# Gated recurrence: each head's norm finished inside the loop over heads, with sums on all partitions and no spreading matmuls

**Profiler page.** The page is one execution under the profiler, slowest core; times in us unless marked ns, Lnnn a source line. Parts: engine busy times, 40 slices in busy tenths (PEclk is TensorE's granted clock), DMA queues, the critical chain, the costliest instruction groups (busy, mean ns, idle before and its releaser), DMA issues. The chain is left out here.

```text
span 2133.4 us, 48800 instructions
## 1 busy us (share of the span) xinstructions
PE 1894.6 (89%) x17676; PEld 1617.7 (76%) x17676; DVE 1684.3 (79%) x3237; ACT 1269.1 (59%) x2610; POOL 592.2 (28%) x473
## 2 busy tenths in 40 slices
PE   1253889899999999999988898989999999999998
PEld 0242667788889888888856655778898898888887
DVE  8899568878888888889744545787788897887896
ACT  3542578656565555655689444876565655655654
POOL 6495057500001022223167301783000001221230
PEclk8555999999999999999999857999999999999999
DMA  2000434555555588889854204445555566888894
GB/s 88 26 1 2 134 112 152 171 180 178 175 170 210 185 297 303 302 282 324 280 188 147 70 5 165 135 144 191 169 182 169 182 211 216 296 301 280 310 329 169
DMA packets 107551, 396.32 MB, mean 186 GB/s; under 512 B 12976, under 2 KB 12976, under 8 KB 107056
## 3 DMA queue, kind: packets, MB, share of 16 engines
q1 hardware_dynamic: 88416, 318.37, 42.7%
q0 software_dynamic: 19024, 76.59, 11.5%
HBM read 388.72 MB, written 6.19 MB: 185 GB/s over the span
## 5 line engine op out<-in xcount | busy, mean ns | idle before, releaser
L229 ACT ACTIVATE wsp<-ring 128x512 f16<-128x512 f32 x1200 | 749.5, 629 | 627.0 <-PE ps L292 598.2
L290 PE MATMUL ps<-hs,wsp 128*128 128x256 f16 (+1 forms) x2672 | 739.5, 277 | 40.7 <-POOL wsp L240 28.7
L291 PE MATMUL ps<-hs,wsp 128*128 128x256 f16 (+1 forms) x2672 | 739.4, 277 | 0.0
L292 PE MATMUL ps<-hs,wsp 128*128 128x256 f16 (+1 forms) x2672 | 739.2, 277 | 0.0
L290 PE MATMUL ps<-hT,wsp 128*128 128x256 f16 x2048 | 558.3, 273 | 6.3 <-DVE hT L1791 6.3
L291 PE MATMUL ps<-hT,wsp 128*128 128x256 f16 x2048 | 558.2, 273 | 0.0
L292 PE MATMUL ps<-hT,wsp 128*128 128x256 f16 x2048 | 558.2, 273 | 0.0
L242 DVE SCALAR_TENSOR_TENSOR wsp<-ring,wsp 128x512 f16<-128x512 f32 x560 | 374.3, 689 | 135.3 <-ACT wsp L229 133.4
L249 DVE SCALAR_TENSOR_TENSOR wsp<-ring,wsp 128x1024 f16<-128x1024 f32 x216 | 264.1, 1224 | 103.2 <-ACT wsp L229 98.5
L290 PEld LDWEIGHTS ps<-hs,wsp 128*128 128x128 f16 x2672 | 262.1, 98 | 90.9 <-POOL wsp L240 34.4
L1550 POOL DMA_INDIRECT big<-in_rows,small x64 | 76.2, 1191 | 886.8 <-DVE small L1472 531.1
(11 more groups left out here) (301 smaller groups left out, 2128.8 us busy)
## 6 DMA issues: line engine op xcount, KB each, us to landing
ring<-in_v SPq DMA_DIRECT2D x256, 512.0 KB, 5.8
ring<-in_ub SPq DMA_DIRECT2D x216, 512.0 KB, 3.3
ring<-in_ua SPq DMA_DIRECT2D x40, 512.0 KB, 3.3
ring<-in_wq SPq DMA_DIRECT2D x32, 512.0 KB, 3.3
ring<-in_win SPq DMA_DIRECT2D x32, 512.0 KB, 3.2
ring<-in_glu SPq DMA_DIRECT2D x16, 512.0 KB, 3.6
big<-in_hgs POOLq DMA_DIRECT2D x1, 4096.0 KB, 13.5
ring<-in_wout SPq DMA_DIRECT2D x8, 512.0 KB, 3.3
```

Of the source, the lines that this page charges most:

```text
L229: nc.scalar.activation(wsp[:, k % 2, 0, cols], ring[:, k, cols], ACT.Copy, scale=scale).then_inc(hi_ready, 1)
L290: nc.tensor.matmul(out, w_hi, hi, start=start, stop=False, **kw)
L291: nc.tensor.matmul(out, w_hi, lo, start=False, stop=False, **kw)
L292: return nc.tensor.matmul(out, w_lo, hi, start=False, stop=stop, **kw)
```

**Old kernel.**

- median time: 2136.46 us
- profiled execution: 2135.13 us, span 2133.4 us
- busy share PE, DVE, ACT, POOL: 89%, 79%, 59%, 28%
- 1235 to 1284 us: busy PE, DVE, ACT: 49.00, 21.64, 24.32 us; granted clock 0.50
- 1284 to 1300 us: busy PE, DVE, ACT: 12.89, 10.00, 4.03 us; granted clock 0.50
- 1300 to 1320 us: busy PE, DVE, ACT: 19.96, 10.13, 9.29 us; granted clock 0.95
- reciprocal of 128x288 in the other norms (L408): 1953 ns
- Sqrt of 8x288 (L2018), with a table load of 1.28 us ahead: 0.49 us
- product of a head with its scale (L2135): 453 ns
- fp16 high half (L337) and low half (L340) of a head: 0.44 and 0.45 us
- sum with 128x128 ones in another norm (L370), granted clock near 1: 406 ns each of two matmuls, weight loads of 190 ns

**Computes.**

```python
def _hgrn2_mixer(h, S0, w_in, lb, norm_w, w_out):          # layer 1; 8 heads of 128
    proj = h @ w_in
    q, fz, iv, g = split(proj)                             # q = silu(q), k and logf from fz, v = iv
    ...
    o, S_last = _gla_chunked(q, k, v, logf, S0)
    o = o * lax.rsqrt(jnp.mean(o * o, axis=-1, keepdims=True) + RMS_EPS)   # per head and token
    o = o * norm_w * jax.nn.silu(g)
    out = o.reshape(nb, L, D_MODEL) @ w_out
    return out, S_last
```

**Modification.** The sums of squares use a full 128x128 matrix of ones, so every partition gets the sum, in one of two PSUM banks per head. Sqrt, reciprocal, product and the fp16 halves of a head are done inside the loop, two to four heads late, each on all 128 partitions; the spreading matmuls, their constants and the wait for them go away.

```diff
-        spread_h = bg(U * 7 + 2 * T, HH * P).rearrange("p (h m) -> p h m", h=HH)
+        std_h = [bg(U * 7 + 2 * T + T * k, T) for k in range(2)]
...
+            def root(h):
+                if h >= 2:
+                    act.wait_ge(hg_h, h - 1)
+                act.wait_ge(hg_ssq, h + 1)
+                nc.scalar.activation(std_h[h % 2], ps[:, 2 + h % 2, 0:T], ACT.Sqrt, bias=epsc[:, 0:1],
+                                     scale=1.0 / P).then_inc(hg_rs, 1)
+            def out_high(h):
+                act.wait_ge(hg_h, h + 1)
+                high_part(h).then_inc(hs_hi, 1)
...
             for h in range(HH):
                 if h + 1 < HH:
                     state_hi(h + 1)
+                if h >= 2:
+                    root(h - 2)
...
+                if h >= 3:
+                    out_high(h - 3)
                 if h == HH - 2:
                     for k in range(2):
                         split_hi(act, "wout", 0, k)
-            act.wait_ge(hg_ssq, HH)
-            nc.scalar.activation(rstd_h, ps[0:HH, 2, 0:T], ACT.Sqrt, bias=epsc[0:HH, 0:1],
-                                 scale=1.0 / P).then_inc(hg_rs, 1)
-            for c in range(KC):
-                act.wait_ge(hg_h, c + 1)
-                high_part(c).then_inc(hs_hi, 1)
+            root(HH - 2)
+            out_high(HH - 3)
+            root(HH - 1)
+            for h in (HH - 2, HH - 1):
+                out_high(h)
...
-            cnt.add(vv.memset(sum_h, 0.0))
-            cnt.link(vv.tensor_copy(spread_h[0:HH], ident[0:HH, 0:HH, None].to_broadcast([HH, HH, P])))
-            cnt.link(vv.memset(sum_h[:, HH - 1:HH], 1.0))
...
+            def out(h):
+                v.wait_ge(hg_rs, h + 1)
+                cnt.link(vv.reciprocal(std_h[h % 2], std_h[h % 2]))
+                v.wait_ge(hg_gate, h + 1)
+                tt(hT[:, h, :], h3(O_)[:, h, :], std_h[h % 2], ALU.mult).then_inc(hg_h, 1)
+            def out_low(h):
+                v.wait_ge(hs_hi, 3 * KC + h + 1)
+                low_part(h).then_inc(hs_lo, 1)
...
                 if h:
                     finish(h - 1)
+                if h >= 2:
+                    out(h - 2)
+                if h >= 4:
+                    out_low(h - 4)
             for k in range(2):
                 split_lo(v, "wout", 0, k)
+            out(HH - 2)
             finish(HH - 1)
-            v.wait_ge(hg_rs, 1)
-            vv.reciprocal(rstd_h, rstd_h).then_inc(hg_ri, 1)
-            v.wait_ge(hg_gate, HH)
-            for h in range(HH):
-                v.wait_ge(hg_bc, h + 1)
-                tt(hT[:, h, :], h3(O_)[:, h, :], ps[:, 4 + h % 4, 0:T], ALU.mult).then_inc(hg_h, 1)
-                if h:
-                    v.wait_ge(hs_hi, 3 * KC + h)
-                    low_part(h - 1).then_inc(hs_lo, 1)
-            v.wait_ge(hs_hi, 4 * KC)
-            low_part(KC - 1).then_inc(hs_lo, 1)
+            out(HH - 1)
+            for h in range(HH - 4, HH):
+                out_low(h)
...
             def square_sums(h):
+                if h >= 2:
+                    pe.wait_ge(hg_rs, h - 1)
                 pe.wait_ge(hg_sq, h + 1)
-                mm_(ps[0:HH, 2, 0:T], sum_h[:, HH - 1 - h:2 * HH - 1 - h], sq[h % 2],
-                    start=(h == 0), stop=(h == HH - 1)).then_inc(hg_ssq, 1)
+                mm_(ps[:, 2 + h % 2, 0:T], ones[:, :], sq[h % 2], start=True, stop=True).then_inc(hg_ssq, 1)
...
-            pe.wait_ge(hg_ri, 1)
             pe.wait_ge(hg_Ss, HH)
             pe.wait_ge(hg_oc, 2 * HH)
-            for h in range(HH):
-                if h >= 4:
-                    pe.wait_ge(hg_h, h - 3)
-                mm_(ps[:, 4 + h % 4, 0:T], spread_h[0:HH, h, :], rstd_h, start=True, stop=True).then_inc(hg_bc, 1)
-            pe.wait_ge(hg_h, HH)
+            pe.wait_ge(hg_rs, HH)
```

More of the change, by code:

```diff
@@ L1852, in build @@
         dec = small[:, 64:64 + 12 * HH].rearrange("p (h c) -> p h c", h=HH)
-        sum_h = small[:, 160:160 + 2 * HH - 1]
-        rstd_h = bg(U * 7 + 2 * T + HH * P, T)[0:HH, :]
         nwv = sb("nwv", [P, 1])
@@ L1890, in build @@
         hg_rs = sem("hg_rs")
-        hg_ri = sem("hg_rstd")
         hg_gate = sem("hg_gated")
-        hg_bc = sem("hg_rstd_spread")
         hg_h = sem("hg_h")
```

**After the run.** New time over old: 0.9954, so close to no change.

The changed kernel takes 2126.92 us (median of 5 runs, 2126.39 to 2127.22) against 2136.46 us before. The ratio is 0.9954, with a 95% interval of 0.9939 to 0.9968: faster by 9.5 us, 0.46%.

A forecast was written before the change was run, and what follows sets the result against it. TensorE was taken to bound the loop over heads, busy all 49 us at granted clock 0.50. 7.2 + 0.7 - 0.5 = 7.4 us gain, nearly all kept, gave 2129.5 us, range 2126.5 to 2133.

The forecast's parts named there:

- the new work fits in the gaps of the loop: In the loop over heads: 2.85 us more per head on VectorE fits its 4.48 us idle, ScalarE's additions its 4.16.
- The feared other side: In the loop: new work queued before the next state split delays TensorE about 1.2 us a head; 2138.5 us, slower 0.04.
- the one table load of ScalarE: In the loop: ScalarE's single table load falls in an idle gap; no separate size given.
- TensorE can start the projection 8.0 us earlier: After the loop: the projection starts at about 1288.9 us instead of 1296.87, after the last state add.
- a stall for head 7: In the projection: head 7's high half comes at about 1292.4 us, earlier matmuls end at 1291.8; costs some 0.7 us.
- the serial stretch: After the loop: 8.0 us earlier start less some 0.7 us of stall, net gain 7.2 us.
- The constants that are no longer made: Before the loop: dropping the constants saves 0.7 us on the state chain.
- the wider load of ones: In the loop, on TensorE: loading 128 columns of ones for the sums costs an allowed 0.5 us over the loop.

**Why the prediction held, and which of its steps failed.**

The main cause of the gain is that the norm's work per head moved from a serial stretch behind the loop into idle time of VectorE and ScalarE inside it. The stage meant below goes from the first matmul of the prompt's chunk states, ahead of the loop, to the second part of the output projection's first two blocks (the first part is 32 matmuls that read the high halves of the eight heads, the second part 16 that read the low halves). From the start of the last sums of squares to that second part it had been 19.57 us; it became 11.68. That is 7.89 of the 9.96 us by which the whole stage got shorter in the traces. With the products and the fp16 halves put back behind the loop, everything else as in the change, the stage became 5.67 us longer and the kernel took 2133.47 us; 2.08 of the 7.89 us stayed even so, and no run splits these between the spreading matmuls that are gone and the Sqrt and reciprocal that moved. The medians of the whole kernel moved by 9.5 us, from 2136.46 to 2126.92.

- **That the new work fits in the gaps of the loop: right.** The forecast was 2.85 us more per head on VectorE and about 0.94 on ScalarE, against 4.48 and 4.16 us of waiting. In a middle head VectorE's wait fell to 1.64 us, by 2.84. ScalarE's fell by 0.94 to 3.22, of which 2.80 now stand ahead of the Sqrt, waiting for the sums, and 0.42 ahead of the copy of the output. The heads did not move apart, and TensorE stayed busy for 49.00 of 49 us. The feared other side, each head's queue holding TensorE up by 1.2 us, did not occur. The wide reciprocal is free of extra cost: 1.93 to 1.95 us on 128 partitions, 1.94 on 8.
- **That the one table load of ScalarE falls into a gap: right.** It moved from 1281.00 us in the kernel before to 1230.46 in the change and took 1283 ns once; the Sqrt, Copy and Square that alternate after it cause no other. The Trainium skill (ScalarE activation tables: per-element evaluation and per-set limits, What a function is on this engine) states the same 1283 ns between two functions of different sets and no switch within one; the trace agrees.
- **That TensorE can start the projection 8.0 us earlier: right in mechanism, 0.35 us too much.** The order was as forecast: reciprocal and product of head 6, then the last state add, on which TensorE waits. From the end of the last sums to the projection's first matmul it took 3.30 us (1284.12 to 1287.42) in place of 11.15. Counted from the start of the last sums, it came 7.65 us earlier.
- **That a stall for head 7 takes back 0.7 us of this: wrong.** No matmul started late for head 7 (by the prediction's own times, 1291.8 and 1292.4 us, the stall was 0.6). The prediction had let the 14 matmuls of the first seven heads take 2.8 us, at 0.203 us each, the mean over the 32 matmuls of the kernel before. That mean mixes the two levels of the clock: before the granted clock rises in this part the matmuls start 0.24 us apart, after it 0.12. At a granted clock of 0.50 the 14 took 3.33 us (1287.42 to 1290.75, which TensorE's rows fill without a gap), so head 7's high half, made by 1290.62, was in time. The clock also rose some 4.5 us after the first matmul in place of 4.9, which made the first part 6.09 us in place of 6.33. So the serial stretch, sized at 7.2 us in all, gave 7.89.
- **The constants that are no longer made, sized at 0.7 us: too small.** The way to the loop got 1.41 us shorter. Putting the constants back as idle work cost 1.16 us there. The term had counted VectorE's busy time, and 0.72 of the 1.41 us is that. The other 0.69 came from the last chunk's 16 matmuls, which took 2.73 us in place of 3.42 (3.17 with the constants put back): the granted clock falls from 1.00 to 0.50 among them, 1.19 us after their start with the change and 0.42 before (0.70 with the constants put back).
- **That the wider load of ones costs TensorE 0.5 us over the loop: wrong in sign.** The loop got 0.66 us shorter. With wide sums alone in the kernel before it got 0.60 shorter (64.95 to 64.35). The 8-column stationary had kept the next head's weight load from starting before the sums ended (0.96 us of idle loader); the 128-column one let it start 0.47 us ahead of its matmul. The prediction had priced the pair of sums alone and not the load behind it. The Trainium skill (TensorEngine Tiling (Array Packing), Key Properties) says that changing the tiling mode drains TensorE, and under Available Configurations it lists 128x32 among the modes. A load that waits for the sums to end fits that, but no run here shows in which mode the narrow matmul ran, so why the load waited stays open.

The sum by the prediction was 7.4 us for the stage, the traces give 9.96. The 2.6 us lacking are 0.7 behind the loop, 0.7 for the constants and 1.2 for the load of ones. The whole kernel kept 8.2 us in the profiled executions (2133.4 to 2125.2) and 9.5 in the medians; the time lies inside the range of 2126.5 to 2133, 0.4 us above its lower end. That it stayed inside is in part luck. All three misses went the same way, two of them hang in part on moments at which the clock falls or rises, which the prediction had not reckoned with, and the time outside the stage, which no edit touches, came to between 2036.1 and 2042.9 us in the profiled executions of the seven kernels.

Two things that the change also does proved to have no part, or a part of their own. The fp16 halves could as well have stayed behind the loop: with them alone put back the stage took 87.40 us against 87.39, because they fit under the 3.3 us in which TensorE waits for the state add and under its first matmuls. And of the 7.89 us behind the loop, 3.2 depend on the projection starting before the last head is scaled: with TensorE made to wait for all eight products the stage took 90.63 us.

**What to carry to other kernels.**

A step that runs once after a loop, for all of its passes, can cost its full length there. Done a pass or two late inside the loop it cost nothing here, as the engines that do it waited longer per pass than it takes, even though it then costs eight reciprocals in place of one. That can be read from the timeline of one pass. Ask after that what the next stage still waits for, the last pass alone or a full set: here that was worth 3.2 us more. Before the mean pace of a row of merged matmuls is used as a price, look whether the granted clock changed inside it: 0.203 us was the mean of 0.24 and 0.12 here. And a narrow stationary saves nothing if the load after it has to wait: the 8-column one made each head 0.10 us longer.

**What had not been expected of the hardware.**

- After a matmul pair with an 8-column fp32 stationary the next 128-column load began 1.06 us after the pair's load and at the same instant as its own matmul; after a pair with 128 columns it began 0.65 us after the pair's load and 0.47 us ahead of its own matmul. At a granted clock of 0.50 that made every head 0.10 us shorter (8.39 to 8.29), although the load of ones itself takes 333 ns against 92.
- TensorE's rows fill all 49.00 us of the loop in both kernels, at a granted clock of 0.50 throughout. In both the clock rose to its upper level among the 32 matmuls of the projection's first part, some 4.9 us after the first of them before and 4.5 us with the change; one such matmul takes 447 ns before the rise and 286 ns after it.
